# Third block's norm one unit sooner and on VectorE alone, the Fourier stage's middle token one step ahead, two prompt key units as the last

### Which function is being tuned?

```python
h = rmsnorm(x, n1) * (1 + scale1) + shift1
proj = h @ w_in                                   # 1024 -> 256 + 768 + 768 + 768
xf, q, k, v = jnp.split(proj, [D_FOURIER, D_FOURIER + D_QK, D_FOURIER + 2 * D_QK], axis=-1)
q = rmsnorm(q per head of 64, qg); k = rmsnorm(k per head of 64, kg)
if rope is not None:                              # the sample only
    q = apply_axial_rope(q, *rope); k = apply_axial_rope(k, *rope)
o = diff_attention(q, k_all, v_all, lam)          # two softmaxes, the second subtracted
o = rmsnorm(o, subg) * (1.0 - lam_init)
mix = concatenate([fourier_mix(xf), o]) @ w_out   # fourier_mix: real part of a 2D FFT
x = x + gate1 * mix
x = x + gate2 * conv_glu(rmsnorm(x, n2) * (1 + scale2) + shift2, ...)
```

### What does the change do?

The norm factor of block 1 is made at step 8, not 9, and the norm's quarters follow at steps 8 to 11, not 9 to 12. All eight modulations of that block are VectorE's, each behind its quarter; before, GpSimd had six of them and VectorE two. The two matmuls of `fourier_halves` go from step 19 to step 18, ahead of the sum of squares and the rotation of the step, and their row is copied out at step 18; the values unit of step 18 waits for that copy, and the first Fourier channels unit only for the values' eviction. The units (12, 2) and (13, 2), two key heads of the prompts, become the last two of the projection, so that the last rotated unit is 39 and not 40, and the loop has one step fewer.

```diff
--- before.py
+++ after.py
@@ -213,7 +213,6 @@
         v_mm, v_eva, v_evd, v_cast = sem("v_mm"), sem("v_eva"), sem("v_evd"), sem("v_cast")
 
         xr_ok, xh_ok, uh_mm, uh_ok = sem("xr_ok"), sem("xh_ok"), sem("uh_mm"), sem("uh_ok")
-        h_p = sem("h_p")
         fu_mm, fu_eva, fu_evd = sem("fu_mm"), sem("fu_eva"), sem("fu_evd")
         fs_mm, fs_b, fs_t, fs_ok = sem("fs_mm"), sem("fs_b"), sem("fs_t"), sem("fs_ok")
         f2_mm, f2_eva, f2_evd = sem("f2_mm"), sem("f2_eva"), sem("f2_evd")
@@ -238,7 +237,7 @@
         n1_blocks = (2, 0, 1)
         order = [(m, b) for m in (2, 3, 0, 1, 4, 5, 6, 7) for b in (2, 0)] + [
             (0, 1), (1, 1), (2, 1), (3, 1), (4, 1), (8, 2), (5, 1), (6, 1), (9, 2), (7, 1), (8, 0), (8, 1), (10, 2), (9, 0), (9, 1),
-            (10, 0), (11, 2), (10, 1), (11, 0), (11, 1), (12, 2), (12, 0), (12, 1), (13, 0), (13, 1), (13, 2)]
+            (10, 0), (11, 2), (10, 1), (11, 0), (11, 1), (12, 0), (12, 1), (13, 0), (13, 1), (12, 2), (13, 2)]
         NU = len(order)
         xf_no = [sum(1 for m, b in order[:u] if m < 2) for u in range(NU)]
         qk_no = [sum(1 for m, b in order[:u] if m >= 2) for u in range(NU)]
@@ -266,9 +265,8 @@
 
         pj_banks = (2, 4, 0, 1)
         first_unit = [min(u for u in range(NU) if order[u][1] == b) for b in n1_blocks]
-        h_dve = [(0, 2, 3, 5, 6), (0, 2, 3, 5, 6), (3, 6)]
+        h_dve = [(0, 2, 3, 5, 6), (0, 2, 3, 5, 6), tuple(range(8))]
         h_act = [(1, 4, 7), (1, 4, 7), ()]
-        h_pool = [(), (), (0, 1, 2, 4, 5, 7)]
 
         def h_count(parts, i, k):
 
@@ -279,14 +277,13 @@
             return (0, 1, 6)[i]
 
         sq1_at = [(2, 0, 5), (2, 1, 6), (2, 2, 7), (2, 3, 7)]
-        rstd1_at = {9: 2}
-        xn1_at = {9: (2, 0, 1), 10: (2, 1, 2), 11: (2, 2, 3), 12: (2, 3, 4)}
-        h1_at = {10: (2, 0, 1), 11: (2, 1, 2), 12: (2, 2, 3), 13: (2, 3, 4)}
-
-
-        T_UH, T_U, T_POS, T_PR = 19, 19, (24, 26), 28
+        rstd1_at = {8: 2}
+        xn1_at = {8: (2, 0, 1), 9: (2, 1, 2), 10: (2, 2, 3), 11: (2, 3, 4)}
+
+
+        T_UH, T_U, T_POS, T_PR = 18, 19, (24, 26), 28
         T_V = (16, 17, 18, 23, 25, 27, 30, 32, 34, 36, 39, 42)
-        T_END = NU + 3
+        T_END = NU + 2
         v_order = (8, 9, 0, 1, 10, 11) + tuple(range(2, 8))
         v_no = [v_order.index(i) for i in range(12)]
         f2 = [(fc, p_) for p_ in range(2) for fc in range(2)]
@@ -508,8 +505,6 @@
                         i = first_unit.index(u)
                         if k in h_dve[i]:
                             h.wait_ge(h_d, h_count(h_dve, i, k))
-                        elif k in h_pool[i]:
-                            h.wait_ge(h_p, h_count(h_pool, i, k))
                         else:
                             h.wait_ge(h_a, h_count(h_act, i, k))
                     ins = h.matmul(bank(pj_banks[u % 4]), win_slots[g][:, k, mc * 128:(mc + 1) * 128], hT[:, k, b * 512:(b + 1) * 512],
@@ -535,7 +530,7 @@
                 h.wait_ge(xf_cp, 6)
                 h.wait_ge(xh_ok, 2)
                 h.wait_ge(xr_ok, 1)
-                h.wait_ge(v_eva, 3)
+                h.wait_ge(v_eva, 2)
                 for fc in range(2):
                     ins = h.matmul(ps_all[0:1, 6 * 512 + fc * 128:6 * 512 + fc * 128 + 128], xh[:, fc:fc + 1], dftc[:, 0:128], start=True, stop=True)
                 ins.then_inc(uh_mm, 1)
@@ -543,7 +538,7 @@
             def fourier_channels(i):
                 bk = 6 + i % 2
                 if i == 0:
-                    h.wait_ge(uh_ok, 1)
+                    h.wait_ge(v_eva, 3)
                 if i == 1:
                     h.wait_ge(v_evd, 3)
                 if i >= 2 and i % 2 == 0:
@@ -600,6 +595,8 @@
                 else:
                     h.wait_ge(v_eva, n)
                     h.wait_ge(v_evd, n)
+                if n == 2:
+                    h.wait_ge(uh_ok, 1)
                 if n == 3:
                     h.wait_ge(fu_eva, 4)
                     h.wait_ge(fu_evd, 4)
@@ -623,12 +620,12 @@
                 for i, q, t_ in sq1_at:
                     if t == t_ + 1:
                         sumsq1(i, q)
+                if t == T_UH:
+                    fourier_halves()
                 if is_qk(t - 1):
                     mean_square(t - 1)
                 if is_rope(t - 3):
                     rotate(t - 3)
-                if t == T_UH:
-                    fourier_halves()
                 if T_U <= t < T_U + 4:
                     fourier_channels(2 * (t - T_U))
                     fourier_channels(2 * (t - T_U) + 1)
@@ -957,8 +954,6 @@
                         square_x(i, q)
                 if t in rstd1_at:
                     rstd_of(rstd1_at[t])
-                if t in h1_at:
-                    h_on_act(*h1_at[t])
                 if t == T_UH:
                     h.wait_ge(uh_mm, 1)
                     h.activation(out=uh, in_=ps_all[0:1, 6 * 512:6 * 512 + 256], func=AF.Copy).then_inc(uh_ok, 1)
@@ -1404,15 +1399,6 @@
             load_win(4)
             load_win(2)
 
-            def h_on_pool(i, q0, q1):
-                b = n1_blocks[i]
-                cnd = 0 if b < 2 else 1
-                for k in h_pool[i]:
-                    if q0 <= k // 2 < q1:
-                        h.wait_ge(xn_ok, 4 * i + k // 2 + 1)
-                        h.tensor_scalar(out=hT[:, k, b * 512:(b + 1) * 512], in0=x[b][:, k, :], scalar1=G1[:, k, cnd:cnd + 1],
-                                        scalar2=mods[:, 0, k, cnd:cnd + 1], op0=ALU.mult, op1=ALU.add).then_inc(h_p, 1)
-
             def reload_x(b):
                 h.dma_start(out=x[b], in_=xT[:, b, :, :]).then_inc(d_xr[b], 16)
 
@@ -1441,8 +1427,6 @@
             for t in range(T_END):
                 if is_qk(t - 1):
                     cast_and_cos(t - 1)
-                if t in h1_at:
-                    h_on_pool(*h1_at[t])
                 if t == 22:
                     h.wait_ge(xn_ok, 12)
                     h.wait_ge(s_pre, 5)
@@ -1450,7 +1434,6 @@
                     h.wait_ge(pj_mm, last_unit(0) + 1)
                     h.dma_start(out=V_cache[:, :, :, 0:128], in_=cv.rearrange("p a (h d) -> p a h d", d=128)).then_inc(d_vc, 16)
                 if t == 24:
-                    h.wait_ge(h_p, h_count(h_pool, 2, 7))
                     h.wait_ge(h_d, h_count(h_dve, 2, 7))
                     reload_x(1)
                 if t == 32:
```

### What did one profiled run look like?

The page is one execution under the profiler, slowest core; times in us unless marked ns, Lnnn a source line. Parts: engine busy times, 40 slices in busy tenths (PEclk is TensorE's granted clock), DMA queues, the critical chain, the costliest instruction groups (busy, mean ns, idle before and its releaser), DMA issues.

```text
span 767.1 us, 13221 instructions; the slowest of 8 cores (761.2 to 767.1 us)
## 1 busy us (share of the span) xinstructions
PE 692.0 (90%) x4522; PEld 344.1 (45%) x4522; DVE 380.6 (50%) x676; ACT 356.6 (46%) x466; POOL 135.3 (18%) x184
## 2 busy tenths in 40 slices
PE   1439789999898998999799999999999999999998
PEld 0114344454466665555444444444444444444443
DVE  0342635565467767444676755555555555211111
ACT  2327645455798899888724533333333323000000
POOL 6001625355322213010013001110011000000000
PEclk9999999999999999999989999999999999999999
DMA  8999812912396619500009903223333122311111
GB/s 232 160 202 212 173 42 57 205 47 107 65 159 101 110 26 185 120 3 1 1 1 162 155 0 56 45 40 55 55 56 56 29 47 38 79 66 58 52 61 55
DMA packets 29600, 64.64 MB, mean 84 GB/s; under 512 B 5344, under 2 KB 12896, under 8 KB 28384
## 3 DMA queue, kind: packets, MB, share of 16 engines
q0 software_dynamic: 20640, 50.34, 36.5%
q1 hardware_dynamic: 8896, 13.46, 5.1%
HBM read 93.15 MB, written 9.44 MB: 134 GB/s over the span
## 4 chain that ended last, share of the span: by engine, by line
PE 73%; DVE 7%; ACT 6%; issue 5%; DMA 5%; POOL 1%; DVEq 0%; ACTq 0%; POOLq 0%
PE ps_all L867 15%; PE ps_all L818 14%; PE ps_all L829 14%; PE ps_all L515 8%; PE ps_all L731 7%; DMA arena<-w_ada 5%; PE ps_all L710 4%; ACT arena L1023 4%; PE ps_all L615 3%; PE ps_all L778 3%; PE ps_all L671 2%; DVE arena L1295 2%; PE ps_all L613 1%; DVE arena L1243 1%; PE ps_all L524 1%
## 5 line engine op out<-in xcount | busy, mean ns | idle before, releaser
L1023 ACT ACTIVATE arena<-ps_all 128x1024 bf16<-128x1024 f32 x156 | 151.3, 1025 | 18.9 <-PE ps_all L711 18.3
L867 PE MATMUL ps_all<-arena 128*128 128x512 bf16 x528 | 114.1, 379 | 0.0
L829 PE MATMUL ps_all<-arena 128*128 128x512 bf16 x504 | 112.4, 379 | 0.8 <-DVE arena L1366 0.8
L818 PE MATMUL ps_all<-arena 128*128 128x512 bf16 x504 | 112.4, 379 | 0.7 <-DVE arena L1308 0.7
L731 PE MATMUL ps_all<-arena 128*128 128x129 bf16 x1248 | 96.9, 223 | 2.2 <-ACT arena L1023 2.1
L731 PEld LDWEIGHTS ps_all<-arena 128*128 128x128 bf16 x1248 | 72.3, 99 | 34.2 <-issue 33.7
L515 PE MATMUL ps_all<-arena 128*128 128x512 bf16 x336 | 83.2, 394 | 4.0 <-DVE arena L1129 4.0
L867 PEld LDWEIGHTS ps_all<-arena 128*128 128x128 bf16 x528 | 51.6, 98 | 62.4 <-issue 0.3
L829 PEld LDWEIGHTS ps_all<-arena 128*128 128x128 bf16 x504 | 49.2, 98 | 60.5 <-issue 1.2
L818 PEld LDWEIGHTS ps_all<-arena 128*128 128x128 bf16 x504 | 49.2, 98 | 60.4 <-issue 1.2
L1076 ACT ACTIVATE arena<-arena 128x1536 f32<-128x1536 f32 (+1 forms) x22 | 31.3, 1424 | 84.4 <-DVE arena L1369 75.6
(11 more groups left out here) (156 smaller groups left out, 808.1 us busy)
## 6 DMA issues: line engine op xcount, KB each, us to landing
arena<-w_ada POOLq DMA_DIRECT2D x24, 512.0 KB, 7.6
arena<-xT POOLq DMA_DIRECT2D x3, 2048.0 KB, 10.6
yT<-arena SPq DMA_DIRECT2D x24, 256.0 KB, 2.0
arena<-w_gate POOLq DMA_DIRECT2D x22, 256.0 KB, 3.9
arena<-w_up POOLq DMA_DIRECT2D x22, 256.0 KB, 5.2
arena<-w_down POOLq DMA_DIRECT2D x8, 704.0 KB, 7.7
arena<-xT POOLq DMA_DIRECT2D x8, 512.0 KB, 35.6
arena<-w_in POOLq DMA_DIRECT2D x3, 1024.0 KB, 33.7
```

The lines of the kernel that those rows point to most:

```text
L818: ins = h.matmul(bank(ffn_bank(f, b)), wg(f)[:, k, :], hT[:, k, b * 512:(b + 1) * 512], start=(k == 0), stop=(k == 7))
L829: ins = h.matmul(bank(ffn_bank(f, 3 + b)), wu(f)[:, k, :], hT[:, k, b * 512:(b + 1) * 512], start=(k == 0), stop=(k == 7))
L867: ins = h.matmul(bank(down_bank(j)), wd[d_][:, f, :], uT[:, f, b * 512:(b + 1) * 512], start=(f == 0), stop=(f == NFC - 1))
L1023: h.activation(out=E.rearrange("p c n -> p (c n)"), in_=ps_all[:, pr[0] * 512: pr[0] * 512 + 1024], func=AF.Exp, scale=0.125).then_inc(e_o ...
```

### What were the times without the change?

| | us |
|---|---|
| time, median of 3 runs | 766.84 (766.23 to 767.02) |
| profiled execution | 768.1 |
| its span on the slowest core | 767.1 |
| TensorE matmul busy | 692.0 (90%) |
| VectorE busy | 380.6 (50%) |
| ScalarE busy | 356.6 (46%) |
| GpSimd busy | 135.3 (18%) |

### Did it help?

Run time stayed within half a per cent, down by 0.32%.

The changed kernel takes 765.0 us (median of 20 runs) beside 767.66 us of the kernel before, run beside it. The ratio is 0.9968, 95% interval 0.9959 to 0.9977: 0.32% or about 2.5 us faster. Runs with a disturbed die are not in the ratio.

A forecast was written before the change was run, and what follows sets the result against it. TensorE was taken to set the pace, so only its few gaps could be won: norm +0.3 us, middle token -1.1, end about -0.5, sum -1.3 to -1.6 us, giving 765.3 us, range 763.2 to 767.6.

The forecast's parts named there:

- The norm part: Third block's norm: GpSimd's casts no longer hold TensorE, VectorE's six more modulations do; rotation near 92.5 us, not 92.16; +0.3 us.
- A modulation costs VectorE 0.64 us: Third block's norm: VectorE gets six more modulations of 0.64 us each, 3.8 us; its queue sum counts 8 x 0.64 us.
- The middle token: Wait of 2.0 us for uh goes, with matmuls 2.2 us; values unit's wait one step sooner returns about 1.1; net -1.1 us.
- The end: Projection's end: rotation's 1.0 us wait for VectorE goes; ScalarE's Ln and Exp precede the first softmax exponential, so about 0.5 us arrives.
- The stages behind pass it on: After the three changed places: the summed gain of 1.3 to 1.6 us is passed on by the later stages.
- The danger: VectorE's eight modulations delay rotations 2 us more, clock stays down longer, seven rotated units leave gaps: about 768.5 us; slower 0.13.

### Why was the prediction right, and where its sum was off?

The forecast was 765.3 us, 1.5 us faster than 766.84, in a range from 763.2 to 767.6; measured were 765.0 us beside 767.66, a ratio of 0.9968, some 2.5 us faster. **Main cause of the outcome: two waits of TensorE got shorter, the one for the middle token's copy (-1.3 us: unit 17 to 20 takes 12.78 us for 14.08) and the one at the hand-over from projection to attention (-1.3 us: the first weighted values start 4.03 us after the last sum of squares, for 5.29; less 0.2 for the new order).** With only these two parts the ratio was 0.9969; alone, the token part gave 0.9982 and the end part 0.9984.

- *The norm part turns a wait for GpSimd into one for VectorE, +0.3 us.* Right, in part by luck. The sum put TensorE's late rotation 0.3 us later. With the norm part alone, unit 9 to unit 15 took 17.38 us for 17.13, and the kernel's ratio was 1.0015 (1.0001 to 1.0028). VectorE now has all twelve operations of the norm ahead of the normalisation that the rotation's cast needs; before, it had four there and two behind it. The earlier start is worth much by itself: with the norm sooner and the six modulations left to GpSimd the ratio was 0.9979 (0.9963 to 0.9996), since GpSimd was idle when the first of them became ready. Handing them all over used this up.
- *A modulation costs VectorE 0.64 us.* Off, and here the luck lies. That was the duration of one beside a working GpSimd. Alone it takes 0.54 us, two of them 1.00 us together; but one that met GpSimd's multiplication by the cosine took 1.49 us. The two errors nearly cancelled: the eight took 4.75 us of VectorE's queue, and 8 x 0.64 us gives 5.12.
- *The middle token: -2.2 us in the old place, +1.1 us in the new, net -1.1 us.* Right within 0.2 us. Unit 19 to 20 takes 2.8 us for 5.2 and unit 17 to 19 takes 10.0 for 8.9, net -1.3 us, with nothing lost behind it.
- *The end: the rotation's 1.0 us wait goes, but only 0.5 us of it arrives, since ScalarE's Ln and Exp stand ahead of the first exponential.* **This is the term that was too small.** It watched the first exponential, and that one did come only 0.35 us sooner (2.11 us after the last sum of squares, for 2.46). What paces the first attention steps is the first weighted values, for they reuse bank 5, and they waited for the last rotary product, third in VectorE's queue. They start 4.03 us after the last sum of squares, for 5.29 before: -1.26 us, less 0.22 us that the seven rotated units in a row cost. One half of the 1.26 us is the product that is gone, and the other is a sum ahead of it in the same queue, which took 1.30 us beside a multiplication of GpSimd and 0.69 us without it. With the order of the last units changed alone the kernel became 1.2 us faster. That VectorE's queue was the bound, and not ScalarE's, was shown on the kernel before by putting the last values eviction behind both operations of the rotation: VectorE's last result came 0.8 us later, the weighted values started 0.59 us later, and ScalarE's first exponential did not move.
- *The stages behind pass it on.* Right for work: from the sixth exponential to the end it took 561.0 us before and 560.7 after (median of the cores), 560.4 with the token part alone and 561.3 with the end part alone. But the forecast counted no clock here. In the kernel before, TensorE waited 1.0, 1.0 and 1.3 us within 4 us, and all eight cores then ran at half clock (1.2 of 2.4 GHz) for 3.4 us around the first weighted values. After the change one wait of 1.5 us is left, and five of eight ran these steps at full clock: from the first weighted values to the sixth exponential they took 2.86 us, the three others 3.9 to 4.3. With the end part alone one core of eight was spared, with token and end together four; with the token part or the norm part alone, none. So the new order of the last units is needed for it, and what else decides it was not isolated. It is worth 1.1 to 1.4 us to a core that keeps the full clock, but not for good on each: core 0, the slowest after the change, kept it here and then ran 6.8 us at half clock from 210 us on, and the time from its sixth to its twenty-first exponential was 18.0 us for 14.6.
- *The danger: VectorE delays the rotations by 2 us more, new gaps between the last rotated units.* It did not come true beyond 0.25 and 0.22 us.

The three terms as the traces have them are +0.25, -1.3 and -1.05 us, together -2.1 us; the timed change, 1.8 to 3.1 us, holds that sum. With the clock's 1.4 us in full it would be 3.5 us, more than was timed, and the slowest core lost its share again.

The Trainium skill's page "SBUF — State Buffer", section "🔬 SBUF: two separate sides", says that VectorE and GpSimd share one port pair: when VectorE's operation has two inputs in SBUF (the on-chip memory) and GpSimd's reads SBUF, or when VectorE's is in a mode that uses two ports, whichever of the two engines starts first has the pair for its whole instruction, and the other blocks. The trace agrees. At the end of the projection VectorE's sum of two SBUF tensors took 0.69 us alone; begun inside a multiplication of GpSimd it took 1.30 and ended 0.55 us behind it. GpSimd's cast took 0.61 us alone and 1.41 when it began inside VectorE's product of the norm.

### What carries over to other kernels?

When a helper engine is late, add up the program order of the engine that takes over its work: the wait keeps its length if all of it lands in the one queue that the same result comes through, while an earlier start with the work still split was worth 0.21% here (0.04 to 0.37%). At the seam of two stages, list every wait of the first instruction that reuses a buffer of the old stage (here banks with a rotary product, a normalisation and a values unit), not only those of the first instruction of the new stage, and look at what the other engine runs beside the queue that it waits for. A gap costs TensorE more than its length when the clock falls behind it, so a part of a gap that is removed can be worth more than its length: in one trace 0.8 us less of a gap came with 1.7 us less behind it.

### What did the runs show of the hardware that was not expected?

- TensorE waits for a late rotation before unit 15. With a gap of 1.7 us there (the norm one step sooner, GpSimd keeping its modulations), none of eight cores fell to half clock behind it (granted clock 1.00, unit 15 to 17 in 6.70 us). With one of 2.5 to 2.6 us, 31 of 40 cores in five kernels did, and with one of 3.0 to 3.1 us 15 of 16 cores in two, for 3.4 us and once for 6.8. In the kernel before, with all eight at half clock, that stretch took 8.38 us, 1.7 us more, twice what the shorter gap itself saved (0.8 us).
- At the hand-over to the attention, the five kernels that keep the old order of the last units have waits of 1.0, 1.0 and 1.1 to 1.3 us (1.9 in one) in a row, and all of their 40 cores ran at half clock there; the three with the new order have one of 1.5 us, and 14 of their 24 cores did.
- The half clock is not the same from core to core of one execution: the same program with the same gap at the end had it on some cores and not on others. Granted clock from 195 to 206 us, cores 4 and 6 after the change (stretch, length, busy time and number of instructions of TensorE, its weight loads, VectorE, ScalarE, GpSimd, then granted clock, DMA share, GB/s):

```profile
195.00:206.00 11.00, 9.21 (x104) 5.78 (x104) 1.45 (x3) 10.83 (x13) 2.79 (x5) 1.00 0.53 87
```

```profile
195.00:206.00 11.00, 8.67 (x64) 4.57 (x63) 4.15 (x7) 8.27 (x11) 5.33 (x8) 0.84 0.29 69
```
